# Gated branch of a hybrid decoder layer: VectorE empties the mixed rows out of PSUM ahead of the LayerNorm shift

**Profiler page.** One profiled execution on the slowest core, in us unless ns is written; L12 is line 12 of the kernel. 1 busy time (PEld: TensorE's weight loads), 2 busy tenths in 40 slices (PEclk: granted clock), 3 DMA queues, 4 the chain that ended last, 5 costly groups with the idle time before them and its releaser, 6 DMA issues. The chain is left out here.

```text
span 1148.8 us, 18974 instructions; the slowest of 8 cores (1134.4 to 1148.8 us)
## 1 busy us (share of the span) xinstructions
PE 1038.7 (90%) x6544; PEld 552.0 (48%) x6544; DVE 764.1 (67%) x1220; ACT 495.9 (43%) x729; POOL 311.2 (27%) x279
## 2 busy tenths in 40 slices
PE   1588966897999899999999889999999999998997
PEld 1576633445655444444444434444444555554443
DVE  5867859993666545555599767777225999996222
ACT  2624552554344444544455535444113555553111
POOL 4131102214100202210200255544224444442222
PEclk9879985778999999999999999999999999998999
DMA  9777327937300344674499699995233455530222
GB/s 140 200 146 149 62 112 154 195 71 84 63 1 1 42 51 52 79 128 74 117 263 262 135 123 129 132 124 74 74 110 121 64 74 79 75 47 13 92 110 92
DMA packets 132971, 118.13 MB, mean 103 GB/s; under 512 B 35556, under 2 KB 117252, under 8 KB 132844
## 3 DMA queue, kind: packets, MB, share of 16 engines
q0 software_dynamic: 102576, 52.47, 37.0%
q1 hardware_dynamic: 30300, 64.44, 18.0%
HBM read 146.24 MB, written 22.56 MB: 147 GB/s over the span
## 5 line engine op out<-in xcount | busy, mean ns | idle before, releaser
L1948 PE MATMUL pp<-hT,gy_region 128*128 128x512 bf16 (+1 forms) x1376 | 302.5, 380 | 5.4 <-DMA gy_region<-w_up 2.9
L1948 PEld LDWEIGHTS pp<-hT,gy_region 128*128 128x128 bf16 x1376 | 132.9, 97 | 166.4 <-issue 8.9
L1960 PE MATMUL pp<-wdn,aT 128*128 128x512 bf16 x748 | 163.1, 381 | 0.0
L1859 POOL TENSOR_TENSOR aT<-Cg,Cv 128x1024 bf16<-128x1024 f32 (+1 forms) x44 | 103.3, 2348 | 162.7 <-DVE Cv L2057 100.3
L1960 PEld LDWEIGHTS pp<-wdn,aT 128*128 128x128 bf16 x748 | 73.6, 98 | 88.9 <-issue 1.7
L1984 ACT ACTIVATE Cv<-pp,bcv,wc 128x1024 f32<-128x1024 f32 (+1 forms) x44 | 52.9, 1201 | 62.9 <-PE pp L1948 62.9
L2011 ACT ACTIVATE junk<-x1t 128x1024 bf16<-128x1024 f32 x17 | 18.0, 1057 | 141.0 <-POOL x1t L1871 141.0
L1984 ACT ACTIVATE Cg<-pp,bcv,wc 128x1024 f32<-128x1024 f32 (+1 forms) x44 | 52.9, 1201 | 57.6 <-PE pp L1948 57.6
L1871 POOL TENSOR_TENSOR x1t<-x1t,yt 128x512 f32<-128x512 f32 x34 | 43.0, 1265 | 126.0 <-DVE yt L2100 126.0
L1588 DVE SCALAR_TENSOR_TENSOR tB<-tB,tZ 128x512 f32<-128x512 f32 (+1 forms) x40 | 24.4, 611 | 78.6 <-ACT tZ L1474 78.6
L1406 PE MATMUL pp<-hT,wga 128*128 128x512 bf16 (+1 forms) x320 | 67.0, 353 | 5.3 <-DMA wyb<-w_gm_out 5.3
(11 more groups left out here) (344 smaller groups left out, 1898.0 us busy)
## 6 DMA issues: line engine op xcount, KB each, us to landing
gy_region<-w_up POOLq DMA_DIRECT2D x44, 512.0 KB, 9.1
xt<-x SPq DMA_DIRECT2D x17, 512.0 KB, 11.7
x1t<-x_scratch SPq DMA_DIRECT2D x17, 512.0 KB, 3.3
y<-x1t SPq DMA_DIRECT2D x17, 512.0 KB, 2.6
wad<-w_ada POOLq DMA_DIRECT2D x8, 1024.0 KB, 15.3
wdn<-w_down POOLq DMA_DIRECT2D x8, 704.0 KB, 9.4
xtB<-x SPq DMA_DIRECT2D x9, 512.0 KB, 9.5
x_scratch<-xtB SPq DMA_DIRECT2D x9, 512.0 KB, 13.8
```

Source lines behind the costliest of these rows:

```text
L1859: e.tensor_tensor(aT[:, i, 0:m], Cg[n % 2][:, 0:m], Cv[n % 2][:, 0:m], ALU.mult).then_inc(s_at, 1)
L1948: ins = e.matmul(ps[:, c0:c0 + n_], W[:, k, half, :], h2T[:, k, t0 + c0:t0 + c0 + n_], start=(k == 0), stop=(k == 7))
L1960: ins = e.matmul(ps[:, h * 512:(h + 1) * 512], aT[:, kc, loc:loc + 128], wdn[:, kc, h * 512:(h + 1) * 512], start=(kc == 0), stop=(kc == 21))
```

**Starting point.**

| what | value |
|---|---|
| time, median of 3 runs | 1157.89 us (1154.4 to 1211.29) |
| span of the profiled core 2 | 1148.8 us (cores: 1134.4 to 1148.8) |
| first to last LayerNorm shift on VectorE | 277.1 to 377.4 us, 17 of them |
| 300 to 377 us: PE, DVE, ACT busy | 76.52, 47.59, 33.51 us of 77.00 |
| granted TensorE clock from 277 to 390 us | 1.00 |
| the two parts of `w_sample` on VectorE (L1575, L1578) | 0.69 and 1.66 us |

**Task.**

```python
def layer_norm(x, g, b):
    xf = x.astype(jnp.float32)
    xc = xf - jnp.mean(xf, axis=-1, keepdims=True)
    y = xc * lax.rsqrt(jnp.mean(xc * xc, axis=-1, keepdims=True) + EPS)
    return (y * g.astype(jnp.float32) + b.astype(jnp.float32)).astype(x.dtype)

def gmlp_gate(u, v, ln_g, ln_b, w_sp, b_sp):
    v = layer_norm(v, ln_g, ln_b)
    ...
    s = jnp.einsum('hts,ncshd->ncthd', w, vc) + jnp.transpose(b_sp[:, :length])[None, None, :, :, None]
    return u * s.reshape(n, t, GM_WIDTH), v

    yg, v_rows = gmlp_gate(jax.nn.gelu(gm_u), jax.nn.gelu(gm_v), p['gm_ln_g'], p['gm_ln_b'],
                           p['gm_w_sp'], p['gm_b_sp'])
    y_b = yg @ p['w_gm_out']
    merged = jax.nn.sigmoid(g_a) * y_a + jax.nn.sigmoid(g_b) * y_b
```

**Change tried.** In VectorE's program for step n, `w_sample` and `mixed(n - 2)` stand ahead of `shift(n - 1)` instead of behind it. No instruction is added or taken away and the other engines' programs stay as they are.

```diff
@@ -1608,16 +1608,16 @@
                 if kind == "item":
                     item(n)
                     continue
+                if n == 2:
+                    w_sample()
+                if n >= 2:
+                    mixed(n - 2)
                 if 1 <= n <= NT:
                     shift(n - 1)
                 if n == NT:
                     sample_rows()
                 if n == 1:
                     masks()
-                if n == 2:
-                    w_sample()
-                if n >= 2:
-                    mixed(n - 2)
                 if n < NT:
                     stats(n)
```

**Predicted.** The prediction took a ring through VectorE, ScalarE and GpSimd to bound plain steps and TensorE the pairs. Some 5.6 us before the first item and 7.5 in pairs, together 13, took 1157.9 us to 1170, likely 1161 to 1178.

**After the run.** New time over old: 1.0074, so slower.

The changed kernel takes 1162.85 us (median of 8 runs, 1157.04 to 1164.53) against 1154.68 us for the kernel before on the same chips. The ratio is 1.0074, with a 95% interval of 1.0054 to 1.0094: slower by 0.7%, or 8.5 us (6.2 to 10.9). The ratio leaves out the two longest of the 8 runs of the kernel before (1211.29 and 1310.18 us), which fell into a second, slower state.

The account below looks back on a forecast made before the run.

Parts of the forecast that it names:

- the stretch: The steps from VectorE's first shift to its last, or to TensorE's seventh item; predicted to lose 13 us together.
- A ring sets the plain steps: Plain steps: shift, normalization, GELUs, statistics, 1/std, next shift set the pace; 4.55 us grows to about 5.5.
- Nothing comes back at the statistics: Plain steps: moving the mixed rows off the statistics' path gains nothing, since the statistics wait for the second GELU anyway.
- Four lengthened steps ahead of the first item: Plain steps before the first item: four steps, each lengthened to about 5.5 us, cost 4 us.
- Step 2: Early step where `w_sample` also precedes the shift: costs one to two us more, first item some 5.6 us late.
- A pair of steps with an item: Steps with items: the shift comes 2 us later, a pair takes 15.5 us, 1.5 more, five times: 7.5 us.
- Nothing is given back: Stages behind the stretch: they depend on it through TensorE's order and weight loads behind items, so the 13 us loss stays.
- The other side: Paired steps: TensorE's slack absorbs the later shift and queues re-align, only plain steps pay: 1162 us; no separate chance given.

**Why the prediction was right in the whole and too large in two terms.**

The main cause of the loss is that the mixed rows, two pieces of VectorE work of 1.13 us (taking them out of PSUM) and 0.69 us (times u), were put ahead of the shift, an operation of 0.15 us for which ScalarE, and through it TensorE, waits. The number that shows it: with the 0.69 us operation alone put back behind the shift, and with it about 0.9 us of each step, 8.1 of the 9.3 us that the stretch had lost come back, and the kernel is at 1.0007 (0.9978 to 1.0035) of the time before. Below, a plain step is one without an item and a pair is two steps with one item; the times are from cores that had TensorE at its upper clock level.

- **A ring sets the plain steps; it lengthens from 4.55 to 5.5 us.** Right: 5.48 us. The ring is VectorE's shift, ScalarE's normalization and GELUs, VectorE's statistics, GpSimd's 1/std, and the next shift. The first 0.99 us of the 2.0 us of mixed rows are free, since VectorE waited that long for 1/std. With 1.13 us ahead of the shift the ring took 4.61 us, with all of it 5.48: a threshold, not a proportion. That it runs through ScalarE's order was shown by taking the GELU of u out of it, with the changed order of VectorE: 5.05 us. The queues work in order: the Trainium skill, "PSUM — Partial Sum Buffer", section "Engine vs sequencer instructions", states that "ScalarE/VectorE/GpSimdE queues are strict FIFO". The trace agrees: the shift waited behind the mixed rows, though 1/std had been ready for 1.12 us.
- **Nothing comes back at the statistics.** Right: they start 2.24 us behind the shift, where it was 2.25, though the mixed rows no longer stand between.
- **Four lengthened steps ahead of the first item cost 4 us.** Right: the statistics fall behind by 3.90 us from step 3 to step 6.
- **Step 2, where `w_sample` comes ahead of the shift too, costs one to two more, so the first item starts 5.6 us late.** This is the first mis-sized term: step 2 cost 0.25 us and the first item starts 4.1 us late. The prediction took it that step 2 waits for its shift. The second shift did move from 4.92 to 8.21 us behind the first, but ScalarE's GELU of v, which the statistics need, had been waiting 1.13 us for TensorE's v, and started only 0.26 us later. With `w_sample` ahead of the shift and the multiplication with u behind it, the statistics of step 2 were not late at all. The third shift is 1.4 us late, nearly all of it by the mixed rows of step 3.
- **A pair of steps with an item goes from 13.97 to 15.5 us, five times 1.5 us.** This is the second mis-sized term: 15.0 us, 5.2 us in all instead of 7.5. The mechanism holds. Behind an item the shift comes 1.90 us later, and of these 0.89 were free, since TensorE, busy with the work ahead of it, came to the mix that much later than its input allowed; 1.01 us are left, against 1.03 measured. The prediction's 1.5 leaves only 0.5 us free. It does not say how it counted, but it put mix, u and v on TensorE at 4.25 us, the sum of their durations, and from the start of the mix to the start of the item the trace has 3.88 us (338.96 to 342.84): the recorded durations reach into the next group. This could be 0.37 of the 0.5 us by which the pair is too long. The Trainium skill, "Perfetto Trace Analysis", section "Identifying the Most-Contended Engine", warns that TensorE's matmul busy share is no good measure of how close it is to its peak; the trace agrees in that the durations of these three groups say 0.37 us more than their starts.
- **Nothing is given back.** Right as far as it can be seen: 9.3 us lost in the stretch against 8.5 us (6.2 to 10.9) on the whole kernel, and 4.1 us lost early were still 4.1 us six items on, when the new order stood in steps 2 to 7 alone. The reason given, weight loads issued behind items, was not tested.
- **The other side: TensorE's slack absorbs the shift in the paired steps.** Wrong. Of the 1.90 us only 0.89 were absorbed, and with the new order from step 8 on alone 5.1 us were lost. That its time, 1162 us, lies beside the measured 1162.85 is chance: it takes only the plain steps' part of the loss, and starts from a base that was 3 us too high.

The prediction's own 1170 us lies 7 us over the measured 1162.85: 3 us are the base, 1157.9 us from the first three runs against 1154.68 from eight, and the rest are the two terms, 5.6 us for 4.1 and 7.5 for 5.2. The measured time is inside the range of 1161 to 1178, at its low edge.

**What to carry to other kernels.**

Order an engine's queue by what the chain that sets the pace waits for, not by how long a result has been ready: a short operation that releases another engine of that chain goes first, and long ones that the chain does not wait for fill the wait behind it. When an order is changed, price it by what exceeds the wait that was there, and separately for each kind of step, since the chain that binds differs: 0.99 us were free in a plain step and 0.89 behind an item, and in step 2, where TensorE set the pace, 3.3 us of lateness of the shift cost 0.25. Before an operation is moved on a second engine, follow what each of its queue neighbours releases: with the changed order of VectorE, putting ScalarE's GELU of v ahead of the normalization lengthened the plain steps from 5.48 to 5.75 us by a new chain through TensorE, and putting its GELU of u last shortened them to 5.05 us but lengthened each pair by 0.48.

**What the runs showed of the hardware.**

The same program in one execution has cores whose stretch differs by more than 3 us: from the first shift to the last the kernel before took 100.4 us on three cores, 102.0 on two and 103.5 on three, and the changed one 110.4, 111.8 or 113.4. The difference lies between the first shift and the third. The windows view of the kernel before from 275 to 285 us points to the cause, core 2 first and core 0 second:

```profile
core 2 of [0, 1, 2, 3, 4, 5, 6, 7], span 1148.8 us
...
275.00:285.00 10.00, 8.85 (x111) 7.06 (x109) 6.77 (x28) 3.98 (x8) 6.24 (x8) 1.00 1.48 135
```

```profile
core 0 of [0, 1, 2, 3, 4, 5, 6, 7], span 1138.3 us
...
275.00:285.00 10.00, 8.63 (x75) 7.64 (x75) 6.77 (x27) 2.27 (x4) 3.18 (x5) 0.66 1.09 101
```

Core 2 has its TensorE at the upper level of 2.4 GHz (1.00), core 0 mostly at that of 1.2 GHz (0.66 on average), and does 75 matmuls where core 2 does 111; the two windows do not hold quite the same work, as the first shift is at 277.08 us on core 2 and at 273.70 on core 0. The same 16 small matmuls of `w_sample` take 2.0 us on core 2 and 3.0 us on core 0. All eight cores fall in line: in the kernel before the three with 1.00 in this window took 100.4 us, the two with 0.83 took 102.0, and the two with 0.66, and one with 0.81 that was still at 0.90 in the next 15 us, took 103.5. In the ten microseconds ahead both stood at 0.66 to 0.70, with TensorE busy for 6.3 us on core 2 and for 8.7 us on core 0. The spread is not the change's: both kernels have it. The Trainium skill, "TensorE: Matmul & The Clock Gate", section "What's actually happening", says that the number of slow matmuls at a kernel's start varies from run to run; the trace agrees in kind and shows it in the middle of a kernel and between the cores of one run. Had the slowest core of before been compared with the slowest of after, 100.4 against 113.4 us, the change would have been charged 13 us from shift to shift instead of 10, and that would have matched the forecast of 13 us for the stretch for the wrong reason.
